# Order on VectorE within an attention unit: low parts of the transposed exponentials before the unit's maximum

### Which function is being tuned?

```python
def attend(q, k, v, scale, mask=None, sink=None):
    s = jnp.einsum('bqhgd,bkhd->bhgqk', q, k) * scale
    ...
    p = jax.nn.softmax(s, axis=-1)
    o = jnp.einsum('bhgqk,bkhd->bqhgd', p, v)

def hybrid_layer(x, ctx, c, c_ctx, lw, pos, update_ctx):
    ...
    o_m = dense_latent_attention(q_m, k_m, v_m, kc_m, vc_m, MLA_SCALE)
    o_s = window_latent_attention(q_s, k_s, v_s, kc_s, vc_s, sink, SWA_SCALE)
    o_a = dense_latent_attention(q_a, k_a, v_a, kc_a, vc_a, AX_SCALE)
    x = x + gate * merge_branches(o_m, o_s, o_a, z_m, z_s, z_a, g, lw)
```

### What does the change do?

In the turn of a unit the event `X` (its row maximum and the bias made of it) moves behind the events `OC` and `TL`. Only VectorE issues anything for `X`, and only ScalarE for `OC`. For `TL` only VectorE issues, too. So the order changes on VectorE alone, and no instruction is added or taken away. What VectorE issues for the two events is

```diff
@@ -469,12 +469,12 @@
                 SB(u)
             if 0 < i <= len(units):
                 emit("N", u=units[i - 1])
-            if u:
-                X(u)
             if turned:
                 emit("OC", pa=turned)
             for t in valued:
                 emit("TL", t=t)
+            if u:
+                X(u)
             if turned:
                 O(turned)
             if u:
```

### What did one profiled run look like?

How to read it: one execution, slowest core, us unless ns; L and a number is a source line. 1 busy time by engine, 2 the same in 40 slices (tenths; PEclk the granted TensorE clock), 3 DMA queues, 4 the chain that set the end, 5 groups by cost and what they waited for, 6 DMA issues and landing times.

```text
span 1785.1 us, 27001 instructions
## 1 busy us (share of the span) xinstructions
PE 1711.1 (96%) x10554; PEld 1498.7 (84%) x10554; DVE 1084.0 (61%) x2185; ACT 1049.3 (59%) x1921; POOL 528.0 (30%) x300
## 2 busy tenths in 40 slices
PE   7999999999999999999999999999999999999997
PEld 3777888889989889899889996788888887888787
DVE  5543776765565566665775655477775756565634
ACT  3433778766666777666321253577776677786322
POOL 1523123222232212212322353322333432332442
PEclk9997999999999999999999999899999999999999
DMA  9111102111121111111644331111212221212642
GB/s 326 40 37 28 26 24 55 27 42 48 42 60 43 47 37 36 42 48 36 201 153 166 118 97 49 40 34 37 60 48 66 72 64 44 60 49 65 200 142 95
DMA packets 178527, 129.53 MB, mean 73 GB/s; under 512 B 21661, under 2 KB 167647, under 8 KB 178400
## 3 DMA queue, kind: packets, MB, share of 16 engines
q1 hardware_dynamic: 174242, 115.37, 22.7%
q10 hardware_dynamic: 2878, 8.24, 1.3%
q0 software_dynamic: 1280, 4.20, 0.7%
HBM read 123.58 MB, written 4.19 MB: 72 GB/s over the span
## 4 chain that ended last, share of the span: by engine, by line
PE 76%; DVE 10%; ACT 7%; issue 3%; POOL 2%; DMA 1%; SPq 0%; DVEq 0%; ACTq 0%; POOLq 0%
PE acc L1357 56%; PE wide L1415 6%; PE ptp L1435 6%; PE pv L1448 4%; PE pv L1449 3%; DVE nmax L1991 2%; ACT e L1682 2%; DVE pt L2016 1%; DMA w_raw<-in_ada_w 1%; POOL h_lo L1844 1%; DVE k_m L1552 1%; ACT w_hi L1600 1%; DVE k_s L1552 1%; DVE q_s L1552 1%; POOL w_lo L1806 1%
## 5 line engine op out<-in xcount | busy, mean ns | idle before, releaser
L1806 POOL TENSOR_TENSOR w_lo<-w_raw,w_hi 128x1024 fp32r<-128x1024 f32 (+2 forms) x192 | 392.0, 2045 | 1085.0 <-ACT w_hi L1600 1084.8
L1357 PE MATMUL acc<-h_hi,w_hi 128*128 128x512 f32 (+2 forms) x1320 | 463.3, 352 | 10.3 <-DVE cq_lo L1554 3.9
L1357 PE MATMUL acc<-h_hi,w_lo 128*128 128x512 f32 (+2 forms) x1320 | 462.0, 351 | 0.0
L1357 PE MATMUL acc<-h_lo,w_hi 128*128 128x512 f32 (+2 forms) x1320 | 457.7, 350 | 0.3 <-POOL h_lo L1844 0.3
L1991 DVE TENSOR_REDUCE nmax<-wide 128x1 f32<-128x768 f32 (+3 forms) x240 | 189.6, 790 | 167.9 <-PE wide L1415 166.2
L1357 PEld LDWEIGHTS acc<-h_hi,w_hi 128*128 128x128 f32 (+1 forms) x1320 | 248.4, 188 | 50.1 <-issue 7.9
L1697 ACT ACTIVATE pt<-ptp 128x512 fp32r<-128x512 f32 (+3 forms) x312 | 165.8, 563 | 210.4 <-PE ptp L1435 208.6
L1357 PEld LDWEIGHTS acc<-h_hi,w_lo 128*128 128x128 f32 (+1 forms) x1320 | 248.2, 188 | 33.4
L1357 PEld LDWEIGHTS acc<-h_lo,w_hi 128*128 128x128 f32 (+1 forms) x1320 | 246.1, 188 | 34.2 <-POOL h_lo L1844 0.5
L1689 ACT ACTIVATE e<-e,einv 128x768 f32<-128x768 f32 (+3 forms) x240 | 193.5, 806 | 70.2 <-DVE einv L2008 69.8
L2016 DVE TENSOR_TENSOR pt<-ptp,pt 128x512 fp32r<-128x512 f32 (+3 forms) x312 | 191.8, 640 | 43.9 <-ACT pt L1697 43.7
(11 more groups left out here) (216 smaller groups left out, 3103.1 us busy)
## 6 DMA issues: line engine op xcount, KB each, us to landing
w_raw<-in_w_in SPq DMA_DIRECT2D x102, 512.0 KB, 3.9
w_raw<-in_ada_w SPq DMA_DIRECT2D x48, 512.0 KB, 5.3
w_raw<-in_w_out SPq DMA_DIRECT2D x16, 512.0 KB, 4.2
w_raw<-in_w_in SPq DMA_DIRECT2D x16, 256.0 KB, 3.3
w_raw<-in_w_o_mla SPq DMA_DIRECT2D x16, 256.0 KB, 2.8
w_raw<-in_w_o_swa SPq DMA_DIRECT2D x16, 256.0 KB, 2.8
w_raw<-in_w_o_ax SPq DMA_DIRECT2D x16, 256.0 KB, 2.9
w_raw<-in_mla_w_uq SPq DMA_DIRECT2D x16, 144.0 KB, 2.4
```

The source lines that it names most:

```text
L1357: ins = nc.tensor.matmul(dst, lhs, rhs, start=first, stop=last)
L1806: nc.gpsimd.tensor_tensor(w_lo[s][:, 0:k], w_raw[s][:, 0:k], f(w_hi[s][:, 0:k]), ALU.subtract).then_inc(w_lo_ready, 1)
```

### What were the times without the change?

| | us |
|---|---|
| time, median of 3 runs | 1783.66 (1782.36 to 1784.66) |
| the profiled execution's span | 1785.1 |
| TensorE matmuls busy | 1711.1 (96%) |
| TensorE weight loads busy | 1498.7 (84%) |
| VectorE busy | 1084.0 (61%) |
| ScalarE busy | 1049.3 (59%) |
| GpSimd busy | 528.0 (30%) |

### What did the forecast say?

The prediction took TensorE to bound the kernel, in the attention too. From 1783.7 us it took off 10 us for shorter value-product waits and added 3 us for later exponentials, giving about 1777 us, range 1767 to 1788 us.

### Did it help?

Slower: a run takes 2.2% more time than it did.

| | before | after |
|---|---|---|
| time, median | 1783.61 us (4 runs, 1782.36 to 1784.66) | 1821.26 us (4 runs, 1819.6 to 1825.72) |
| profiled span | 1785.1 us | 1823.6 us |
| TensorE matmuls busy | 1711.1 us | 1727.4 us |
| VectorE busy | 1084.0 us | 1078.5 us |
| ScalarE busy | 1049.3 us | 1050.0 us |

The changed kernel is slower: ratio 1.0222 (95% interval 1.0198 to 1.0245), 37.7 us by the medians. VectorE and ScalarE do the same work as before, so the loss is not in work but in what starts later.

A forecast was written before the change was run, and what follows sets the result against it.

The forecast's parts named there:

- TensorE bounds the kernel, and the change can only act through its waits: Whole kernel, attention included: projections fill the turns, no work is added or removed, so only TensorE's remaining waits can change.
- 10 us less waiting of the value product for the low parts: TensorE's value product: 0.7 us off each of 15 waits, 21.2 us in all, about 10 us gained.
- The low parts, which wait for their high parts for 43.7 us only, fit in that gap: VectorE, where on time: low parts fit in its 166.2 us of waiting for scores ahead of the maximum.
- 3 us for later exponentials: Where VectorE is behind, maximum and exponentials come up to about 1.3 us later, ScalarE's copies later too: 3 us lost.
- The wait for the summed outputs stays, since its sum still follows both: TensorE's wait for the summed outputs stays at 9.0 us, as the sum follows maximum and low parts either way.
- The strongest way to the other side, 1787 us: Attention loop with little slack: 1.3 us more in 10 of 240 units costs 13 us; slower by over 0.2% given 0.20.

### Why was the prediction wrong: the low parts held up what releases the exponentials?

**The main cause.** With the low parts ahead, the exponentials are released too late. VectorE takes its instructions in order, so the maximum, whose scores are ready, stands behind each low part's work and behind its wait for ScalarE's high copy. In sum over the 240 units the maximum starts 285 us later after its scores than before: 170 us of that is work on low parts, 72 us idle time, 43 us other work. The exponentials start 0.76 us later in the mean, and 19.3 of the 38.5 us by which the profiled span grew stand ahead of scores, whose wait for the exponentials grew from 1.2 to 12.6 us. With only the product that releases the exponentials put behind the low parts, and reduction and low parts where they were, the kernel took 1814.63 us, 33.6 us over the kernel before: late exponentials alone are enough for nearly all of the harm. There the low parts waited 39.9 us for their copies, hardly other than the 43.7 us of the kernel before. With low parts that don't wait for the copies, and are mostly shorter, the same order cost 13.8 us against the order of before with the same low parts. So both the work and the wait stand in the way of the maximum; what each costs of the 37.7 us stays open.

The Trainium skill, page "PSUM — Partial Sum Buffer", section "Engine vs sequencer instructions", states that the queues of ScalarE, VectorE and GpSimd are "strict FIFO". The trace agrees: in the changed kernel no reduction passes a low part that waits, and the reduction's own wait for scores fell from 166.2 to 7.8 us.

**TensorE bounds the kernel, and the change can only act through its waits: held in the main.** VectorE's and ScalarE's work is unchanged (1078.5 and 1050.0 us busy), and most of the growth is later starts of TensorE's matmuls at full clock; 7.0 of the 38.5 us stand at the lower granted clock, which the prediction didn't have.

**10 us less waiting of the value product for the low parts: too much, and the sign right.** The low parts came 0.62 us earlier, and TensorE's wait for them fell from 21.2 us (15 waits) to 14.7 us (12 waits). At 1187 us a wait of 1.22 us became one of 0.46 us, by 0.76 us, as forecast; in most turns there was no such wait to shorten. By that row early low parts had 21.2 us to gain at most, and the change got 6.5.

**"The low parts, which wait for their high parts for 43.7 us only, fit in that gap": this step failed.** It took the low parts for work that is done before the scores come. Instead 170 us more of their work stood between the scores' end and the maximum. The 43.7 us, too, were measured with the maximum standing in front: a reduction of 0.95 us for 768 columns, begun when the scores came, covered the time in which ScalarE made the copies. With the maximum taken away the wait was 186.2 us, of which VectorE spent some 60 us with the scores ready. In much of the gap of 166.2 us in which VectorE waited for scores the high copies weren't ready either.

**3 us for later exponentials, since TensorE hardly waits for them: this failed most.** A total wait of 1.2 us says that the exponentials were on time. It doesn't say by how much. 0.54 us of lateness, with the reduction left in place, was enough for 33.6 us more, though TensorE's scores waited only 1.8 us for the exponentials there: more of it came ahead of projections and value products. In some turns the delay is handed on: late exponentials hold up the high copies that ScalarE makes next, these the low parts, and these the next maximum. Near 1217 us the maximum started 1.67 us after its scores began, where it had been 0.64 us. In the mean the high copies start only 0.14 us later, so this isn't the rule.

**"The wait for the summed outputs stays, since its sum still follows both": failed.** It grew from 9.0 to 19.8 us. The sum follows both in either order, but the sums start 0.23 us later in the mean. The likely reason is that VectorE's idle time for the high copies is no longer covered by the maximum and pushes what stands behind; no run shows it by itself.

**The strongest way to the other side, 1787 us, named much of the right mechanism**, the loop over maximum, exponentials and next scores, with 10 units late by 1.3 us. Sized rightly it would have been most units: in the two dense branches, 160 units, the exponentials waited for the bias in 43 before and in 143 after.

**A lower granted clock, which the prediction left out,** takes a part. The profile shows 1.2 GHz for 90.1 us after and 72.7 us before, with starts of 512-column matmuls 0.43 us apart in place of 0.23, and 7.0 of the 38.5 us stand in matmuls at that level. The four executions of the changed kernel had mean granted clocks of 0.975 to 0.980, 20 of the kernel before 0.978 to 0.986. Whether the later releases lowered it isn't shown. Of the 10.4 us that the projections lost (steps in front of `acc` matmuls), 3.6 us are of this kind; the rest has no experiment of its own, and later releases by ScalarE and VectorE are the likely reason.

### What carries over to other kernels?

A small wait in the profile says that a result came in time, not how much later it might come. Before work is moved ahead of something on an in-order engine, count its own length as lateness of all that now stands behind it, and ask when its inputs are ready: the wait that it shows in its old place is measured behind the instruction that is to be moved away. Where one engine feeds two consumers, put first what is ready first (here the maximum, whose scores come when the high copies are still being made), and measure the slack of each consumer by adding a delay in front of it alone.

### What did the hardware show that I had not expected?

Both outputs of VectorE (the release of the exponentials, and the low parts and output sums) were tight, though it is busy for 61% of the span only. A reduction of 0.68 us, added in each unit behind the release of the exponentials, cost 53 us (1833.6 against 1781.0), and ahead of it 74 us (1855.5).

A subtraction on VectorE with both float32 operands in SBUF took 0.67 us for 512 columns, as long as the one with an operand in PSUM, where no GpSimd operation ran beside it, and 1.56 us in the mean where one did (107 of the 288 passes over 0.5 us). The Trainium skill, page "SBUF — State Buffer", section "SBUF: two separate sides", describes a port pair that VectorE and GpSimd share, as an exclusive lock held for a whole instruction, taken by VectorE operations with two SBUF inputs, against a GpSimd operation that reads SBUF, among others. The durations agree: the kernel's own subtraction of the low part, with one operand in PSUM, took 0.68 us with GpSimd busy beside it or not. A scalar product with its one float32 operand in SBUF was lengthened too: over all widths 0.41 us in the mean where hardly any GpSimd operation ran beside it, 1.14 us where one did (109 of 312 passes).
